# Attention in a two-layer hybrid backbone: probabilities scaled in place by the reciprocal of their row sums, in the place of reciprocals spread by TensorE

### What is the reference?

```python
def _gqa(q, k, v):
    s = jnp.einsum('bqgrd,bkgd->bgrqk', q, k).astype(F32)
    pr = jax.nn.softmax(s, axis=-1).astype(v.dtype)
    return jnp.einsum('bgrqk,bkgd->bqgrd', pr, v)
```

### What does the change do?

The reciprocal of a row's sum was taken for both heads of a pair at once. TensorE spread it over the 64 rows of a head by a product with the identity, VectorE copied that from PSUM (`rec`) and multiplied the heads by it. Now VectorE takes the reciprocal for each head by itself and multiplies the probabilities in place, 128 x 512 or 128 x 256, before TensorE turns them. This stands where the reciprocal stood, ahead of the next pair's row maxima. The transposes wait for `probs_scaled`. The heads are copied out as they are. `scores` still waits for the exponentials alone.

```diff
@@ TensorE, scores(i)
                         if i > 0:
-                            p.after("probs_ready")
+                            pe.wait_ge(S["probs_ready"], 2 * (PAIRS_BEFORE[l] + i - 1) + j + 1)
@@ TensorE, turn_probs(i)
-                    if i == pairs - 1:
-                        p.after("probs_ready", 2)
                     for j in range(2):
+                        p.after("probs_scaled")
                         if i > 0:
                             p.after(("probT_act", "probT_dve")[j])
@@ TensorE, attend(i)
-                            mm(ps[64 * j:64 * j + 64, other + i % 2, 0:P], v_nat[:, v0 + kk, j * HD:(j + 1) * HD],
+                            last = mm(ps[64 * j:64 * j + 64, other + i % 2, 0:P], v_nat[:, v0 + kk, j * HD:(j + 1) * HD],
                                probT[:, i % 2, j, kk * P:(kk + 1) * P], start=(kk == 0), stop=(kk == nk - 1))
-                    p.after("rec_ready")
-                    c = 2 * (i % 4)
-                    for j in range(2):
-                        last = mm(ps[64 * j:64 * j + 64, other + i % 2, P:2 * P], sm[:, 2, c + j:c + j + 1].to_broadcast([P, HD]), ident,
-                                  start=True, stop=True)
                     p.sig(last, "pv_done")
@@ VectorE
-                def invert_sums(i):
-                    c = 2 * (i % 4)
-                    p.after("probs_ready", 2)
-                    p.sig(V.reciprocal(sm[:, 2, c:c + 2], sm[:, 1, c:c + 2]), "rec_ready")
+                def scale_probs(i):
+                    c, keys = 2 * (i % 4), T if i // 4 < 2 else L
+                    for j in range(2):
+                        p.after("probs_ready")
+                        p.chain(V.reciprocal(sm[:, 2, c + j:c + j + 1], sm[:, 1, c + j:c + j + 1]))
+                        p.sig(TS(prob[:, i % 2, j, 0:keys], prob[:, i % 2, j, 0:keys], sm[:, 2, c + j:c + j + 1], None, ALU.mult),
+                              "probs_scaled")
-                def divide(i):
+                def keep_heads(i):
                     t, b = i // 4, i % 4
                     dve.wait_ge(S["pv_done"], PAIRS_BEFORE[l] + i + 1)
-                    if i > 0:
-                        p.own("o_ready")
-                    p.chain(V.tensor_copy(rec[:], ps[:, other + i % 2, P:2 * P]))
-                    p.sig(TT(oT[:, b, t * P:(t + 1) * P], ps[:, other + i % 2, 0:P], rec[:], ALU.mult), "o_ready")
+                    p.sig(V.tensor_copy(oT[:, b, t * P:(t + 1) * P], ps[:, other + i % 2, 0:P]), "o_ready")
@@ VectorE, the loop over the pairs
                 for i in range(pairs):
-                    invert_sums(i)
+                    scale_probs(i)
                     if i + 1 < pairs:
                         row_max(i + 1)
...
                     if i >= 1:
-                        divide(i - 1)
+                        keep_heads(i - 1)
                     copy_probs(i)
...
-                divide(pairs - 1)
+                keep_heads(pairs - 1)
```

More of the change, by code:

```diff
@@ L294, in backbone @@
         y_odds = [at("y_odd0", 32, [4, P]), at("y_odd1", 38, [4, P])]
-        rec = at("rec", 154, [P])
         hrs, ars = at("hrs", 180, [T]), at("ars", 182, [T])
@@ L331, in backbone @@
             "qk_ready", "heads_squared", "head_ss", "head_rms", "heads_scaled", "heads_ready", "heads_transposed", "qkT_ready",
-            "scores", "row_max", "probs_ready", "rec_ready", "turned_psum", "probT_act", "probT_dve", "pv_done", "o_ready",
+            "scores", "row_max", "probs_ready", "probs_scaled", "turned_psum", "probT_act", "probT_dve", "pv_done", "o_ready",
             "att_sq", "att_summed", "att_rms", "att_normed", "att_hi", "att_ready", "part_half", "part_read", "tail_half", "tail_block",
```

### Where does the old version spend its time?

The page is one execution under the profiler, slowest core; times in us unless marked ns, Lnnn a source line. Parts: engine busy times, 40 slices in busy tenths (PEclk is TensorE's granted clock), DMA queues, the critical chain, the costliest instruction groups (busy, mean ns, idle before and its releaser), DMA issues. The chain is left out here.

```text
span 1297.0 us, 18101 instructions
## 1 busy us (share of the span) xinstructions
PE 1239.0 (96%) x7532; PEld 997.2 (77%) x7532; DVE 706.1 (54%) x1206; ACT 521.4 (40%) x903; POOL 1.7 (0%) x8
## 2 busy tenths in 40 slices
PE   5999999999999899999999999999998998999997
PEld 3666767777676677777777788768877777999997
DVE  5654347958766734423222323556579777555554
ACT  4352445442544432222112222346555355543444
POOL 0000000000000000000000000000000000000000
PEclk9999999999999999999999999999999999999999
DMA  9833343431022264444544322313334213655653
GB/s 341 276 120 106 98 147 121 156 120 59 17 66 82 67 221 174 151 163 162 191 160 168 120 88 93 106 49 97 99 100 129 80 35 97 195 180 184 187 171 125
DMA packets 132457, 171.91 MB, mean 133 GB/s; under 512 B 9332, under 2 KB 112406, under 8 KB 132376
## 3 DMA queue, kind: packets, MB, share of 16 engines
q1 hardware_dynamic: 131892, 170.58, 40.8%
q10 hardware_dynamic: 484, 0.18, 0.1%
HBM read 169.69 MB, written 1.05 MB: 132 GB/s over the span
## 5 line engine op out<-in xcount | busy, mean ns | idle before, releaser
L1680 DVE TENSOR_TENSOR w_lo<-w_raw,w_hi 128x1024 fp32r<-128x1024 f32 (+1 forms) x220 | 264.1, 1204 | 318.1 <-ACT w_hi L1321 317.6
L1321 ACT ACTIVATE w_hi<-w_raw 128x1024 fp32r<-128x1024 f32 (+1 forms) x220 | 228.5, 1042 | 396.1 <-DMA w_raw<-in_w_gu_dram 182.9
L665 PE MATMUL ps<-h_hi,w_hi 128*128 128x512 f32 (+1 forms) x896 | 312.8, 349 | 4.0 <-ACT gate L1612 2.0
L666 PE MATMUL ps<-h_lo,w_hi 128*128 128x512 f32 (+1 forms) x896 | 304.7, 340 | 0.0
L667 PE MATMUL ps<-h_hi,w_lo 128*128 128x512 f32 (+1 forms) x896 | 304.5, 340 | 0.0
L665 PEld LDWEIGHTS ps<-h_hi,w_hi 128*128 128x128 f32 x896 | 171.2, 191 | 38.3 <-issue 20.1
L665 PE MATMUL ps<-f_hi,w_hi 128*128 128x512 f32 (+1 forms) x544 | 188.2, 346 | 5.7 <-DVE att_lo L2211 2.7
L667 PEld LDWEIGHTS ps<-h_hi,w_lo 128*128 128x128 f32 x896 | 171.2, 191 | 19.2
L666 PEld LDWEIGHTS ps<-h_lo,w_hi 128*128 128x128 f32 x896 | 171.5, 191 | 17.0
L667 PE MATMUL ps<-f_hi,w_lo 128*128 128x512 f32 (+1 forms) x544 | 183.4, 337 | 0.0
L666 PE MATMUL ps<-f_lo,w_hi 128*128 128x512 f32 (+1 forms) x416 | 140.3, 337 | 0.0
(11 more groups left out here) (308 smaller groups left out, 1566.4 us busy)
## 6 DMA issues: line engine op xcount, KB each, us to landing
w_raw<-in_w_gu_dram SPq DMA_DIRECT2D x88, 512.0 KB, 3.6
w_raw<-in_w_in_dram SPq DMA_DIRECT2D x60, 512.0 KB, 3.8
m_raw<-in_w_mod_dram SPq DMA_DIRECT2D x32, 512.0 KB, 4.9
w_raw<-in_w_down_dram SPq DMA_DIRECT2D x32, 512.0 KB, 3.5
m_even<-in_w_mod_dram SPq DMA_DIRECT2D x12, 1024.0 KB, 5.8
m_odd<-in_w_mod_dram SPq DMA_DIRECT2D x12, 1024.0 KB, 5.9
m_first<-in_w_mod_dram SPq DMA_DIRECT2D x16, 512.0 KB, 10.5
w_raw<-in_w_out_dram SPq DMA_DIRECT2D x16, 512.0 KB, 3.4
```

The source lines that it names most:

```text
L665: mm(o, w_hi[:, i % RING, w], hi[:, 0:n], start=first and k == 0, stop=False)
L666: mm(o, w_hi[:, i % RING, w], lo[:, 0:n], start=False, stop=False)
L1321: A(w_hi[:, i % RING, w], w_raw[:, i % RING, w], ACT.Copy).then_inc(w_hi_done, 1)
L1680: TT(w_lo[:, i % RING, w], w_raw[:, i % RING, w], w_hi[:, i % RING, w].bitcast(F32), ALU.subtract).then_inc(w_lo_done, 1)
```

### How fast was the old version?

| quantity | value |
|---|---|
| time, median of 3 runs | 1298.62 us (1298.24 to 1299.06) |
| span of the profiled execution | 1297.0 us |
| TensorE matmuls (PE) | 1239.0 us busy, 96% |
| VectorE (DVE) | 706.1 us busy, 54% |
| ScalarE (ACT) | 521.4 us busy, 40% |
| attention pairs, layer 0 | from about 333 to 395 us |
| attention pairs, layer 1 | from about 1032 to 1067 us |
| 1030 to 1045 us (15 us) | PE 14.42, DVE 13.64, ACT 9.94 us busy |
| 1045 to 1062 us (17 us) | PE 17.00, DVE 11.86, ACT 8.97 us busy |

### What was expected?

TensorE, busy 96% of the span, was taken to bound the kernel, with VectorE's program order second in attention. Losses of 2.7 and 3.1 us (+5.8) less 3.2 us gained made +2.6 us: 1301.2 us, range 1295.5 to 1305.

### Did it help?

New time over old: 1.0048, so close to no change.

The changed kernel takes 1306.05 us (median of 10 runs, 1301.19 to 1308.08), the kernel before 1298.84 us (10 runs, 1296.23 to 1302.43). The ratio is 1.0048, with a 95% interval of 1.0035 to 1.0061: about 6.2 us slower (4.5 to 7.9 us by the interval; the two medians are 7.2 us apart).

What follows compares the result with a forecast made beforehand.

Steps and rivals of the forecast that it cites:

- The gain: Attention pairs with a half block behind them: TensorE keeps 0.32 us each without the spreading products, 10 x 0.32 = 3.2 us gained.
- The start of each layer's attention: First pairs, VectorE also doing Hyena products: scaling delays hy_lo and row maxima, losing 2.7 us in layer 0, 3.1 in layer 1.
- The pairs with a half block behind them: Five pairs in each layer: the half block hides VectorE's added work, net about 0.9 us a pair; TensorE keeps its 0.32 us.
- The plain 256-key pairs: Attention pairs of 256 keys without a half block: the scalings fit where VectorE already waits, nothing gained or lost.
- One reading: Attention stage: pairs without a half block of the output projection turn over in 3.4 to 4.4 us.
- The way to the other side: Slips at the start overlap, 2 us lost, TensorE keeps 0.32 us in 18 pairs: 1294.9 us; faster by over 0.2% given 0.17.

### Why was the prediction wrong?

Attention works in pairs (128 queries, two heads), and behind some pairs TensorE does half a block of the output projection. The change takes out TensorE's spreading of reciprocals and makes VectorE multiply the probabilities, with TensorE's transposes waiting for that. The prediction was 1301.2 us (1295.5 to 1305), that is +2.6 us. Measured were 1306.05 us and a ratio of 1.0048 (1.0035 to 1.0061), about +6.2 us: the time lies above the range. The direction was right; the size was not, because one step was wrong.

The two attention stretches of TensorE, from the scores of pair 1 to the sums over the heads, grew by 4.53 us in layer 0 (64.94 to 69.47) and 1.51 us in layer 1. The +6.04 us split as follows. Each entry is a difference of two kernels' profiles, cut at the same instructions:

| us | layer 0 | layer 1 | both |
|---|---|---|---|
| spread reciprocals removed, nothing in their place | -2.22 | -0.95 | -3.17 |
| VectorE's reciprocals and multiplications, nobody waiting for them | +3.03 | +2.47 | +5.50 |
| transposes waiting for them, in that place of VectorE's order | +3.72 | 0.00 | +3.72 |
| sum (before to after) | +4.53 | +1.51 | +6.04 |

The first row comes from a kernel with the division left out altogether (1295.22 us). The second compares with it a kernel in which VectorE does the same reciprocals and multiplications in the same place, into a spare tile, while the transposes wait for the exponentials alone (1302.91 us).

The main cause is the added VectorE work, which costs 9.2 us against 3.2 us saved: 5.5 us because it fills VectorE ahead of row maxima and Hyena products, and 3.7 us because transposes wait for it behind other work.

**The gain.** The prediction gave TensorE 0.32 us in ten pairs, 3.2 us. With the division left out altogether, 3.17 us were saved (ratio 0.9982). That the total held is luck, as both factors were off: in a pair that TensorE bounds, the distance from the products with the values to the transposes went from 1.24 to 1.02 us, so 0.22 us and not 0.32 us, and more pairs than ten gained. How much of the 3.17 us is TensorE's, and how much VectorE's (which also lost a copy and a reciprocal), was not separated.

**The start of each layer's attention.** The prediction had 2.7 us lost in layer 0 and 3.1 us in layer 1, because VectorE is nearly full there with the Hyena products. The mechanism was right: TensorE's wait for `hy_lo`, the low part of these products, went from 0.15 to 1.49 us, and it was 1.5 us also when nobody waited for the multiplications. The sizes were somewhat too large: the work cost 2.17 us to the scores of pair 5 in layer 0 and 2.20 us in layer 1, where 0.27 us came after. One reason is that two reciprocals and two multiplications of 512 keys take 1.20 us of VectorE's queue from start to start (340.78 to 341.98), not 1.4: an instruction of 486 ns lets the next start after 0.40 us. With gain and loss together, layer 1 was forecast at +1.5 us and measured at +1.51 us, but there too by luck: loss and gain were each forecast about 0.6 us too large.

**The pairs with a half block behind them: the step that failed.** The prediction said that where a half block of the output projection follows, it hides the added work, and TensorE keeps its 0.32 us. In layer 0 that failed in three of the five such pairs. The time between the scores around the half block should have shrunk by 0.32 us each time; it grew by 1.34 us in pair 7 (512 keys), 0.61 us in pair 9 and 1.36 us in pair 11 (256 keys). Against the kernel that does the same work with nobody waiting for it, that is 1.52, 0.78 and 1.46 us, and no other part of layer 0 differs by more than 0.03 us: these three places are the whole 3.7 us.

A half block cannot hide this wait, because in TensorE's program order the transposes stand ahead of it. TensorE stopped ahead of the transposes of these pairs for 1.29, 0.45 and 1.15 us, as the profile counts it, and only then came to the half block. VectorE had slack, but at the wrong place. At the end of the pair before (6, 8 and 10) it adds the residual of the last half block (0.87 us) and, after pairs 6 and 10, rounds the low part of a weight tile (1.22 us); only then it scales. Before the change that did no harm, since the reciprocal was needed a pair later. With the scaling put ahead of the residual and the low part, and nothing else changed, layer 0's stretch took 65.73 us in the place of 69.47, the same as with nobody waiting (65.75 us), and the kernel 1301.58 us. The Trainium skill, "TensorE: Matmul & The Clock Gate", section "Architectural detail: the array is 16× 32×32, not 1× 128×128", calls VectorE's queue strictly first in, first out; the trace agrees: pair 7's exponentials and their sums had ended by 368.25 us, yet the reciprocal of the first of them starts at 370.58 us, when the rounding ahead lets it.

**The plain 256-key pairs.** The prediction said nothing either way, and that nearly held. From the scores of pair 9 on, the parts without one of those half blocks changed by -0.24 us in all. Inside that sum the row maxima of pair 14, which come later behind the scaling, cost 0.87 us ahead of the scores of pair 15, and the rest gave back 1.1 us. One reading was wrong: pairs without a half block turn over in about 3.4 to 4.4 us only where they have 512 keys; before the change those with 256 keys took 2.0 to 2.5 us.

**The way to the other side.** The prediction named overlapping slips at the start as the way to 1294.9 us. They were smaller than forecast, but the waits ahead of the half blocks outweighed it. Only with the division left out did the kernel end near that, at 1295.22 us.

What stays open: whether the 5.5 us come more from the length of the multiplications or from the doubled reciprocals with a wait each. That was not tried. It is also not shown how much of the whole kernel's 6.2 us comes from the clock: the mean granted clock was 0.988 in the changed kernel's runs and 0.989 in those of the kernel before, which would be about 1 us of the span (an estimate from these two means), and the split above is taken where it was 1.00.

### What carries over to other kernels?

Work taken from the bounding engine and given to a less busy one has to be checked against the new deadline, not against the other engine's idle share: list what stands ahead of it in that engine's program order at each place, and who waits for it now. Here VectorE was 54% busy, and the multiplications still cost 5.5 us by the row maxima and Hyena products that they held up and 3.7 us where less urgent work stood ahead of them; moving them ahead of that work gave back all of the 3.7 us and none of the 5.5 us. A long stretch of work hides only what comes behind it in its engine's program order, not a wait that stands ahead of it. Matmuls taken out are worth the start-to-start distance that shrinks (here 0.22 us), not the time that they occupied (0.32 us).

### What did the runs show of the hardware that was not expected?

The same waits end in a fall of TensorE's clock in one execution and not in another. In one of two profiles of the changed kernel the granted clock was 0.55 between 342 and 349 us, near the lower of its two levels (1.2 of 2.4 GHz), and 2.08 us were lost by the scores of pair 5. In the four microseconds before, TensorE was busy for 2.60 us. In the other profile of the same kernel the same four microseconds of work (339.48 to 343.48 us) had it busy for 2.60 us too, and the clock stayed at 1.00 for the seven microseconds behind them. The kernel with the scaling put first had 2.60 us there, the one with nobody waiting 2.38 us, and both kept 1.00; before the change it was 3.61 us. The Trainium skill, "TensorE: Matmul & The Clock Gate", section "What's actually happening", says that recent activity decides between the two rates; the fall behind a stretch of waits agrees with it, and the executions that did not fall show that the amount of waiting alone does not tell when.
